# Expert part of a hybrid encoder block: dense matrix products over all 16,384 experts, or an indirect gather of 128 expert rows per token

## What was changed

TensorE has nothing to do after the scores. A slot is one of the 128 experts of a token; for a block of 128 tokens and a slot, POOL issues one indirect DMA that fetches 128 rows of `peer_u` by the numbers in `idx[:, t, s]`, one row to a partition, and 16 slots later one of `peer_v` (`pool_experts`): 4 x 128 slots x 2 = 1024 gathers of 512 KB, into rings of 8 buffers each. VectorE multiplies a gathered row of `peer_u` with the token's row and sums it (`dve_dot`), ScalarE makes Gelu for 8 slots at a time (`act_gelu`), VectorE multiplies by the gates (`dve_weight`) and adds the weighted row of `peer_v` to `X` (`dve_expert`). VectorE routes block 0 ahead of all this, and blocks 1 to 3 in pieces during slots 0 to 95 of the block before. The gain of the norm is multiplied into `u2tok` during the scores. Each block is normed and stored during the next one.

```diff
+    NU_BUF, NV_BUF, GRP, LEAD = 8, 8, 8, 16
...
+            if c == first["pq"] + 2:
+                e.wait_ge(gemm_done, 2 * first["pq"])
+                e.dma_start(wffn[:], norm_ffn_w.rearrange("(a n) -> a n", a=1).broadcast_to([P, D])).then_inc(wn_in[0], 16)
+        e.wait_ge(gemm_done, 2 * NCH)
+        e.dma_start(wfin[:], norm_final_w.rearrange("(a n) -> a n", a=1).broadcast_to([P, D])).then_inc(wn_in[1], 16)
...
+            if NPQ + 4 <= c < NPQ + 4 + TT:
+                t = c - NPQ - 4
+                e.tensor_tensor(u2tok[:, t, :], u2tok[:, t, :], wffn[:], ALU.mult).then_inc(u2_gain, 1)
...
-        o.did(e.tensor_copy(scur[:], sc[:, bass.ds(t, 1)].rearrange("p a s n -> p (a s) n")))
...
+        e.scalar_tensor_tensor(out=idx[:, t, :], in0=R2[:, 0, :], scalar=float(P), in1=R2[:, 1, :],
+                               op0=ALU.mult, op1=ALU.add).then_inc(idx_ready, 1)
...
+    def pool_experts(e):
+        e.wait_ge(gemm_done, 2 * NCH)
+        e.wait_ge(w_lo, NCH)
+
+        def gather(dst, table, n, got):
+            t, s = n // SLOTS, n % SLOTS
+            e.indirect_dma_start(dst, None, table, bass.IndirectOffsetOnAxis(ap=idx[:, t, s:s + 1], axis=0)
+                                 ).then_inc(got, 16)
+
+        for n in range(NSL + LEAD):
+            if n < NSL:
+                if n % SLOTS == 0:
+                    e.wait_ge(idx_ready, n // SLOTS + 1)
+                wait_if(e, dot_done, n - NU_BUF + 1)
+                gather(Ub[:, n % NU_BUF, :], peer_u, n, u_got[n % NU_BUF])
+            if n >= LEAD:
+                m = n - LEAD
+                wait_if(e, v_added, m - NV_BUF + 1)
+                gather(Vb[:, m % NV_BUF, :], peer_v, m, v_got[m % NV_BUF])
+
+    def dve_dot(e, n):
+        t, s = n // SLOTS, n % SLOTS
+        ub = Ub[:, n % NU_BUF, :]
+        e.wait_ge(u_got[n % NU_BUF], 16 * (n // NU_BUF + 1))
+        e.tensor_tensor_reduce(ub, ub, u2tok[:, t, :], 1.0, 0.0, ALU.mult, ALU.add, acts[:, t, s:s + 1]
+                               ).then_inc(dot_done, 1)
+
+    def dve_weight(e, g):
+        t, cs = g // GPB, slice(g % GPB * GRP, (g % GPB + 1) * GRP)
+        e.wait_ge(gelu_done, g + 1)
+        e.tensor_tensor(gelu[:, t, cs], gelu[:, t, cs], gts[:, t % 2, cs], ALU.mult).then_inc(w_ready, 1)
+
+    def act_gelu(e, g):
+        t, cs = g // GPB, slice(g % GPB * GRP, (g % GPB + 1) * GRP)
+        e.wait_ge(dot_done, (g + 1) * GRP)
+        e.activation(gelu[:, t, cs], acts[:, t, cs], ACT.Gelu).then_inc(gelu_done, 1)
+
+    def dve_expert(e, n):
+        t, s = n // SLOTS, n % SLOTS
+        e.wait_ge(v_got[n % NV_BUF], 16 * (n // NV_BUF + 1))
+        if n % GRP == 0:
+            e.wait_ge(w_ready, n // GRP + 1)
+        wait_if(e, v_added, n)
+        e.scalar_tensor_tensor(out=X[:, t, :], in0=Vb[:, n % NV_BUF, :], scalar=gelu[:, t, s:s + 1], in1=X[:, t, :],
+                               op0=ALU.mult, op1=ALU.add).then_inc(v_added, 1)
...
+    ROUTED, EXP_GROUP, GATES, OUT, NORM, LAG = 96, 12, 112, 24, 32, 16
...
             dve_routing(e, o)
...
+            for _ in route(e, o, 0):
+                pass
+            dve_gates(e, o, 0)
+            e.wait_ge(wn_in[1], 16)
+            for n in range(NSL):
+                t, s = n // SLOTS, n % SLOTS
+                if s == 0 and t + 1 < TT:
+                    pieces, spent = route(e, o, t + 1), 0.0
+                dve_dot(e, n)
+                if n >= LAG:
+                    if n % GRP == 0:
+                        dve_weight(e, (n - LAG) // GRP)
+                    dve_expert(e, n - LAG)
+                if t + 1 < TT and s < ROUTED:
                     for cost in pieces:
                         spent += cost
...
+                if s == GATES and t + 1 < TT:
+                    dve_gates(e, o, t + 1)
+                if s == NORM + GRP and t >= 1:
+                    dve_norm(e, o, t - 1)
+            for n in range(NSL - LAG, NSL):
+                if n % GRP == 0:
+                    dve_weight(e, n // GRP)
+                dve_expert(e, n)
+            dve_norm(e, o, TT - 1)
```

More of the change, by code:

```diff
@@ L1402, in block_kernel @@
     NPQ = first["pq"]
[L1403 to L1405 removed]
+    SLOTS = P_HEADS * TOPK
+    NSL = TT * SLOTS
+    GPB = SLOTS // GRP
     def pe_routing(e):
@@ L1580, in pool_onehots @@
[L1580 to L1596, removed]
-        ins.then_inc(gq_mm, 1)
@@ L1753, in block_kernel @@
-    EARLY = G_END + 4
-    assert EARLY + GRP <= E_TILES
-    def early(E):
-        return E - EARLY if EARLY <= E < EARLY + GRP else None
-    def groups(e, step):
-        for x in range(GRP, 8):
-            step(e, x, x)
-        with e.Fori(1, NITER) as it:
-            for x in range(8):
-                step(e, it * 8 + x, x)
+    def pool_experts(e):
[15 more added lines that the diff above has]
+                gather(Vb[:, m % NV_BUF, :], peer_v, m, v_got[m % NV_BUF])
@@ new lines, in act_norm, with dve_norm @@
+    def act_norm(e, t):
+        e.wait_ge(v_added, SLOTS * (t + 1))
+        wait_if(e, f_st, 16 * t)
+        e.activation(ost[:], X[:, t, :], ACT.Square, accum_out=stat[:, t:t + 1]).then_inc(f_sq, 1)
+        e.wait_ge(f_sq, t + 1)
+        e.activation(stat[:, 4 + t:5 + t], stat[:, t:t + 1], ACT.Sqrt, bias=epsc[:, 0:1], scale=1.0 / D
+                     ).then_inc(f_rt, 1)
+    def dve_norm(e, o, t):
+        e.wait_ge(f_rt, t + 1)
+        o.then(e.reciprocal(stat[:, 8 + t:9 + t], stat[:, 4 + t:5 + t]))
+        e.scalar_tensor_tensor(out=ost[:], in0=X[:, t, :], scalar=stat[:, 8 + t:9 + t], in1=wfin[:],
+                               op0=ALU.mult, op1=ALU.mult).then_inc(f_out, 1)
@@ L1907, in _ @@
             dve_routing(e, o)
-            dve_turn_u(e, 0, 0)
-            dve_turn_u(e, 1, 1)
-            def beside_routing(t):
-                pieces = route(e, o, t)
-                for x in range(R_TILES):
-                    dve_hidden(e, t * R_TILES + x, x % 4)
-                    if x == 2 and not (isinstance(t, int) and t == 0):
-                        dve_route_out(e, t - 1)
-                    spent = 0.0
+            for _ in route(e, o, 0):
+                pass
+            dve_gates(e, o, 0)
@@ L1955, in _ @@
-            groups(e, dve_second)
-            for n in range(2 * E_TILES - 10, 2 * E_TILES):
-                dve_add_output(e, n, n % 8)
-            e.wait_ge(wf_in, 16)
-            for t in range(TT):
-                e.wait_ge(f_rt, t + 1)
-                o.then(e.reciprocal(stat[:, 8 + t:9 + t], stat[:, 4 + t:5 + t]))
-                e.scalar_tensor_tensor(out=ost[:, t, :], in0=X[:, t, :], scalar=stat[:, 8 + t:9 + t], in1=wfin[:],
-                                       op0=ALU.mult, op1=ALU.mult).then_inc(f_out, 1)
+                if s == GATES and t + 1 < TT:
+                    dve_gates(e, o, t + 1)
```

385 lines of the change are left out of this document (47 added, 338 removed).

## The program it belongs to

```python
q = (ut @ w_q).reshape(TOK_BLOCK, PEER_HEADS, 2, KEY_HALF)        # 128 tokens a block, 8 heads
sc = jnp.einsum('thid,ind->thin', q, sub_keys)                    # 2 x 128 scores a head
v_top, i_top = lax.top_k(sc, PEER_TOPK)                           # 16 of each half
cand = v_top[:, :, 0, :, None] + v_top[:, :, 1, None, :]          # 256 candidates a head
best, pos = lax.top_k(cand, PEER_TOPK)                            # 16 experts a head
idx = jnp.take_along_axis(cand_idx, pos, axis=-1)                 # 128 expert numbers a token
gate = jax.nn.softmax(best, axis=-1)
act = jax.nn.gelu(jnp.einsum('td,thkd->thk', ut, peer_u[idx]))
return jnp.einsum('thk,thkd->td', gate * act, peer_v[idx])
```

## The kernel as it stood

| | us |
|---|---|
| runs | 2504.21, 2504.45, 2538.57 |
| median | 2504.45 |
| span of the profiled execution | 2530.3 |
| time of the profiled execution | 2538.57 (the only run that is longer than the span), so 8.3 lie around the span |
| TensorE matmul busy | 2443.8 (97% of the span) |
| VectorE busy | 1632.4 (65%) |
| ScalarE busy | 905.3 (36%) |
| GpSimd busy | 455.0 (18%) |
| DMA | 330.26 MB, mean 131 GB/s |

### Profiler output for the unedited kernel

One profiled execution on the slowest core, in us unless ns is written; L12 is line 12 of the kernel. 1 busy time (PEld: TensorE's weight loads), 2 busy tenths in 40 slices (PEclk: granted clock), 3 DMA queues, 4 the chain that ended last, 5 costly groups with the idle time before them and its releaser, 6 DMA issues.

```text
span 2530.3 us, 38021 instructions
## 1 busy us (share of the span) xinstructions
PE 2443.8 (97%) x13493; PEld 2069.5 (82%) x13493; DVE 1632.4 (65%) x2743; ACT 905.3 (36%) x1472; POOL 455.0 (18%) x455
## 2 busy tenths in 40 slices
PE   7999989999999999999999999999999999999998
PEld 5997868887797888888788888888788888888886
DVE  5535553434443288889699999995276666666664
ACT  4253334445333122222344444443232232233322
POOL 0000000000000000000477777774010001111000
PEclk9999997779999999999999999999999999999999
DMA  4212210001332133333244444446476666666661
GB/s 135 92 48 87 78 36 27 19 9 64 112 119 67 67 125 122 125 121 124 100 167 166 166 166 162 162 163 219 153 233 193 191 197 199 197 189 187 191 193 50
DMA packets 203938, 330.26 MB, mean 131 GB/s; under 512 B 12117, under 2 KB 133026, under 8 KB 201794
## 3 DMA queue, kind: packets, MB, share of 16 engines
q1 hardware_dynamic: 180354, 219.27, 27.6%
q0 software_dynamic: 23488, 109.72, 12.1%
HBM read 255.55 MB, written 73.40 MB: 130 GB/s over the span
## 4 chain that ended last, share of the span: by engine, by line
PE 92%; DVE 3%; ACT 2%; issue 1%; DMA 1%; SPq 0%; POOL 0%; ACTq 0%; DVEq 0%
PE ps L404 76%; PE ps L1633 4%; PE ps L1595 4%; PE ps L760 2%; PE ps L776 1%; PE ps L667 1%; DMA hid<-act_dram 1%; PE ps L1421 1%; PE ps L359 1%; PE ps L739 1%; ACT PT L985 0%; PE ps L681 0%; DVE wL L389 0%; ACT Pr L976 0%; PE ps L664 0%
## 5 line engine op out<-in xcount | busy, mean ns | idle before, releaser
L1584 POOL TENSOR_TENSOR oneI<-oneE,rest 128x512 bf16<-128x512 bf16 x256 | 356.0, 1409 | 661.6 <-DVE oneE L1573 661.5
L404 PE MATMUL ps<-actH,UTh 128*128 128x512 f32 x1024 | 412.1, 402 | 5.9 <-DVE UTl L1663 5.9
L404 PE MATMUL ps<-actH,UTl 128*128 128x512 f32 x1024 | 401.6, 392 | 0.0
L404 PE MATMUL ps<-actL,UTh 128*128 128x512 f32 x1024 | 399.8, 390 | 0.0
L404 PE MATMUL ps<-Vh,Wh 128*128 128x512 f32 x1024 | 398.5, 389 | 0.7 <-ACT ga L1656 0.7
L404 PE MATMUL ps<-Vl,Wh 128*128 128x512 f32 x1024 | 398.3, 389 | 0.0
L404 PE MATMUL ps<-Vh,Wl 128*128 128x512 f32 x1024 | 398.3, 389 | 0.0
L1656 ACT ACTIVATE ga<-ps 128x512 f32<-128x512 f32 x128 | 76.4, 597 | 546.1 <-PE ps L404 546.1
L1724 DVE TENSOR_TENSOR Vl<-Vraw,Vh 128x1024 fp32r<-128x1024 f32 x128 | 156.1, 1220 | 150.5 <-ACT Vh L1710 150.4
L1663 DVE TENSOR_TENSOR UTl<-ps,UTh 128x512 fp32r<-128x512 f32 x256 | 164.5, 685 | 115.5 <-ACT UTh L1649 109.5
L404 PEld LDWEIGHTS ps<-actH,UTh 128*128 128x128 f32 x1024 | 193.2, 189 | 42.7 <-DVE UTl L1663 6.8
(11 more groups left out here) (324 smaller groups left out, 4029.8 us busy)
## 6 DMA issues: line engine op xcount, KB each, us to landing
Uraw<-in_peer_u SPq DMA_DIRECT2D x128, 512.0 KB, 3.7
Vraw<-in_peer_v POOLq DMA_DIRECT2D x128, 512.0 KB, 4.2
act_dram<-ga SPq DMA_DIRECT2D x128, 256.0 KB, 2.1
G_dram<-Gst POOLq DMA_DIRECT2D x16, 2048.0 KB, 6.8
Gt<-G_dram SPq DMA_DIRECT2D x32, 1024.0 KB, 8.3
hid<-act_dram SPq DMA_DIRECT2D x128, 256.0 KB, 3.2
wraw<-in_w_in SPq DMA_DIRECT2D x12, 1024.0 KB, 5.0
wraw<-in_w_in SPq DMA_DIRECT2D x16, 512.0 KB, 3.6
```

Source lines behind the costliest of these rows:

```text
L404: ins = e.matmul(out_ap, a, b, start=first_mm and i == 0, stop=last_mm and i == n - 1)
L1584: ins = e.tensor_tensor(oneI[:, q % 2, k], oneE[:, q % 2], rest[:, bass.ds(n * 4, 4)].unsqueeze(2).broadcast_to([P, 4, P]), ALU.mult)
```

## Forecast, written ahead of the run

TensorE was taken to bound the kernel before, VectorE's queue after: 886 + 49 + 4 + 1306 + 147 + 10 + 4 + 7 = 2413, DMA 10, 8 around the span, less 34, gave 2397 us; whole range 2320 to 2900.

## On the chip

Run time went down by 3.0%.

The changed kernel takes 2440.8 us, the median of 2420.02, 2440.8 and 2444.58. Against the 2504.45 of before it is faster: ratio 0.9695, 95% interval 0.9594 to 0.9796. 2397 was forecast, so the sign is right and the gain is 64 us instead of 107.

A forecast was written before the change was run, and what follows sets the result against it.

The forecast's parts named there:

- slots: 1306 + 147 + 10 + 4 + 10: Expert part: 512 slots 1306 us, routing of blocks 1 to 3 147, gate multiplications 10, three norms 4, DMA lag 10.
- around the span: Time outside the profiled span: 8.3 us, from a profiled execution taken as 2538.57 us with a span of 2530.3.
- The front: Work up to the last copy of scores: 886 us, less 34 us of slow-clock loss taken as absent from a typical run.
- The dot: VectorE's product and sum per slot: 1.35 us, made of 1.20 plus 0.15 for reading its sum.
- The half-rate dot: Rival, VectorE in each slot: the dot takes twice as long, 548 us more, 2945 us in all; chance 0.05.
- The routing of blocks 1 to 3: VectorE between slots: on the path, no longer beside TensorE's work, 3 x 49 = 147 us.
- POOL: The 1024 gathers: 0.53 to 1.41 us each, taken as 0.8, hidden behind VectorE and charged nothing.
- this rival: POOL is the pace: each gather waits for VectorE's instruction, then costs 0.53, 1.73 us together; 2701 us; chance 0.12.
- Taking turns: Rival, expert part: each gather holds VectorE for d, giving 2397 + 1024 d, 2940 us at d of 0.53; chance 0.22.
- Scattered rows: Rival, gather transfers: scattered rows move slower, 2694 us at 304 GB/s or 2484 at 345; chance 0.17.
- the slot's upper bound: VectorE's time per slot at most 2.63 us, with the dot at 1.20 + 0.23 = 1.43.
- The forecast's own range: Whole kernel: 2290 us (slots of 2.33) to 2470 (slots of 2.63, DMA 35, the front's 34); forecast's chance 0.44.

The follow-up runs named there:

- e1: Against the changed kernel, both long VectorE instructions of a slot take their second operand from PSUM; median 2337.7 us, ratio to before 0.9229, stretch 1400.3 us.
- e6: Against the changed kernel, routing of blocks 1 to 3 left out, numbers and gates of block 0 used for all; 2397.51 us, stretch 1482.0 us.
- e7: Against e1, routing of blocks 1 to 3 left out, numbers and gates of block 0 used for all; 2254.88 us, stretch 1312.3 us.
- e3: Against the changed kernel, VectorE's dot and weighted sum cover 64 of 1024 columns, gathers unchanged with 4 KB rows; 2256.11 us, stretch 1315.6 us.
- e8: Against e1, weighted sum moved to TensorE with diagonal matrices made by ScalarE; median 2259.59 us, ratio to before 0.900, stretch 1326.9 us.

## Review

### Why the prediction was right in sign and 44 us off

Its sum against the profiled execution after, term by term:

| step | forecast | measured | difference |
|---|---|---|---|
| front up to the end of the scores | 886 - 34 = 852 | 877.6 | +25.6 |
| routing of block 0, to the first gather | 49 | 54.1 | +5.1 |
| first gather until the first dot | 4 | 4.9 | +0.9 |
| slots: 1306 + 147 + 10 + 4 + 10 | 1477 | 2431.7 - 936.6 = 1495.1 | +18.1 |
| end | 7 | 7.3 | +0.3 |
| around the span | 8.3 | 1.8 | -6.5 |
| sum | 2397 | 2440.8 | +44 |

**The front.** The step that failed is "I take this loss to lie in the front ... and to be absent from a typical run after the change". The slow clock is still there. The row of the profile after for the stretch of the earlier trace rows is

```profile
443.00:506.00 63.00, 61.33 (x335) 55.04 (x334) 21.52 (x45) 25.84 (x58) 0.00 (x0) 0.72 0.07 19
```

a granted clock of 0.72 where it was 0.73. Nothing in the change touches this stretch, and three runs were too few to take 34 us off: in the 14 runs of the kernel before that stand beside the experiments it took 2503 to 2537 us, with a median of 2524, and the mean granted clock was higher in the shorter ones (0.984 at 2503.19 us, 0.969 at 2537.42). Against 2524 the changed kernel gains some 80 us rather than 64. The front after was 8 us shorter than the 886 all the same; by the starts of the first gather (914 to 956 us in the experiments) that is within what it varies by from one execution to the next.

The 8.3 us around the span were a misreading, as far as the record tells: in every execution that has both numbers the time is 1.5 to 1.9 us over the span (2505.2 us with a span of 2503.6). Then the profiled execution of before took about 2532 us and was none of the three timed ones, and it lies 27 us from the median and not 34. The forecast's sum stays as it is, since 2 - 27 is 8 - 34 within 1 us. This is inferred; no number shows which execution was profiled.

**The dot.** This term was the most mis-sized one. Forecast 1.35 from its start to the next with the read counted; it takes 1217 ns and the read of 81 ns is hidden: the weighted sum starts 1.14 us after the dot (1101.12 to 1102.26) and the next instruction 1.19 us later. A slot of VectorE is thus 2.33 us, the lower end of my bounds, and the 1306 us were 113 too many.

**The half-rate dot.** Refuted: 1217 ns, against 1220 for the plain product. The rule of the Trainium skill (Vector Engine (DVE) Microarchitecture Reference, Points that are easy to get wrong) doesn't hold for this case's dot, which has both sources in float32 in SBUF and a sum. With the second source in PSUM (e1) it took as long, 1211 ns, and the weighted sum 1287 against 1284.

**The routing of blocks 1 to 3.** "No longer beside TensorE's work, but on the path: 147". In the changed kernel it isn't (25 us, e6); it becomes so only once the gathers stop waiting (88 us, e1 against e7).

**POOL.** This is the step that failed in mechanism: "I take 0.8 and charge nothing". A gather costs POOL 1.46 us: 0.94 by itself, 0.30 of gap that I had no term for, and 0.22 of waiting for VectorE. That is above the 1.42 that I had named as the point from which POOL is the pace. So it was this rival, with a chance of 0.12, that came true, and in its mechanism too: a gather waits for VectorE's instruction in progress and then costs its own time. Its working, with 1.46 in place of 1.73 and the front as measured, gives 877.6 + 54.1 + 1024 x 1.46 + 14 + 1.8 = 2442. That the forecast's own sum came within 18 us of the slots' time was luck: it summed VectorE's queue, which was not the pace, and rated it 113 us too high, and POOL's pace, which it left out, is worth about as much.

**Taking turns.** The rival was half right. The engines exclude each other, but it costs VectorE nothing (its two groups are as long in the changed kernel as in e1), so 1024 x d with d on VectorE is 0. POOL alone waits, and it mattered because POOL is the pace. The Trainium skill (SBUF — State Buffer, Who interferes with whom) has the exclusion between GpSimd's SBUF reads and VectorE instructions with two SBUF inputs, as an exclusive lock on the ports that the two share. The traces agree that a gather is such a reader, and that VectorE instructions with one SBUF input don't count. They agree that a gather waits for VectorE's instruction to its end (from some 0.13 us into the gather on), but not that a gather in turn keeps the lock for its own whole length: in the timeline of e3 the gather of 1499.01 gets on when the product ends at 1501.01 and takes until 1501.83, and VectorE's next product with two SBUF operands starts at 1501.05 and takes 2.29 us, like the one before.

**Scattered rows.** Refuted in the kind: 420 GB/s in e3 and e7. The 345 to 387 GB/s of the changed kernel are the rate at which POOL asks. That the engines' busy share is 0.95 to 0.99 even so is not explained by any run.

**Slips in the prediction's numbers.** The 0.23 us of the slot's upper bound stands in no row (the two that it names have 0.15 and 0.19). The forecast's own range doesn't add up: slots of 2.33 give 2397 - 113 = 2284, and the three terms of its upper end give 2397 + 41 + 25 + 34 = 2497, not 2470. One slice of the expert part of before moved 100 GB/s, less than the 120 named. None of these changes the forecast.

### What to carry to other kernels

An indirect gather costs GpSimd its own time per instruction (here 1.24 us for 128 rows with its gap, the same for rows of 1 and of 4 KB); multiply that by the number of gathers before anything else. While GpSimd gathers, keep the second operand of VectorE's long instructions out of SBUF: two copies into PSUM per block gave 107 us here. And a busy share is no bound: the chain of waits named POOL where the slices showed VectorE and DMA at 9 tenths and POOL at 7 or 8.

### What the runs showed of the hardware that I had not expected

- A gap of 0.30 us stands ahead of every gather, whatever it fetches (1 KB or 4 KB rows) and whatever VectorE does. No run tells its cause.
- A gather that meets a VectorE instruction with two SBUF operands ends 0.80 to 0.82 us after that instruction's end, in the changed kernel and in e3, if more than some 0.13 us of it are left when the gather starts. With less it takes its 0.94 us.
- Gathered rows of 4 KB came at 420 GB/s in e3, e7 and e8, more than the 401 of the plain loads in the earlier trace rows, at a busy share of 1.03; with 0.98 it was 364 GB/s in the changed kernel. The busy share says little about what is left. In e7, where POOL asks for 423 GB/s, the gathers land later and later, so 420 is near the most that the engines give here.
- The read of VectorE's accumulator takes 81 ns and costs its queue nothing measurable (the next instruction starts 1.14 us after the dot that takes 1.21).
- A float32 matmul of 128x512 stands as two records of 0.62 us in e8 (2048 records for 1024 matmuls), at a granted clock of 0.99 to 1.00, while TensorE was busy 79%.
